# V's scratch rearranged by pair of heads, with its stores moved to SyncE, in a dilated-attention layer

## The chip, the cores and the metric

The kernel runs on the 8 cores of one Trainium2 chip. Every core runs the same program on its own 1024 tokens of the prompt (with the 2048 tokens before them, the halo) and on four sequences of the sample. The metric is device time in microseconds (us) of the slowest core.

## The reference

One layer of a decoder. `z = rms_norm(x) @ w_in` gives q, k, v, a gate ga, and u, vc, gb.

```python
q, k, v, ga, u, vc, gb = jnp.split(z, SPLITS, axis=-1)   # z: (B, T, 7168)
q, k = _rope(q, pos), _rope(k, pos)                      # 16 heads of 64
# attention: for (window, d) in ((128,1), (512,4), (2048,16)):
#   keys at distances 0, d, 2d, .., window; softmax of each
#   the three merged, weighted by their softmax denominators
oc = u * (tril(w_s) @ vc + b_s)                          # chunks of 128, 8 groups
y  = x + concat([oa * silu(ga), oc * silu(gb)]) @ w_out
return rms_norm(y, final_g), and k, v of the last 2048 tokens, k, v, vc of the sample
```

## The kernel before

All five instruction streams are written by hand and walk through two lists of events, `ORDERP` (projections) and `ORDERA` (attention); an engine does what an event holds for it, in that order, and waits on semaphores.

**Projections.** Tokens come in 25 blocks: 0 to 15 are the halo, 16 to 23 the core's own, 24 the 16 rows of the sample. For a block n, SyncE (SP) loads x (event `X`, L1364) and a rope table (L1367), ScalarE (ACT) and VectorE (DVE) normalise it (`S`, L843 and L1025), TensorE (PE) transposes it (`T`, L673), and ACT and DVE copy the halves of the result into `xnT` (L852, L1033). A projection tile k (event `N`, L689) is 16 matmuls of one block with 512 columns of w_in, into one of two PSUM banks, `nbank(k)`; it waits until tile k-2's bank is free (`s_natf`). There are 160 tiles. The first 100 are K (pieces 0 and 1) and V (pieces 2 and 3): tiles 0 to 31 are blocks 0 to 7 (20 to 31 all V), 32 to 79 the blocks 8 to 19 with four tiles each (two K, two V), 80 to 84 K of blocks 20 to 24 for piece 0, 85 to 89 for piece 1, 90 to 94 and 95 to 99 V. `order_p` builds the list: in the stretch of four tiles a block, a block is transposed every third tile from tile 35 to tile 77; block 24, the sample, comes just before tile 84, its own first one.

**A tile of V** (ACT, event `E`): 48 tiles of V go to the scratch `vscr` in DRAM. ACT waits until `vbf[v % 2]`'s last store has landed (`s_vs`), copies the bank to it in bf16 (L879), waits for its own copy, and issues the store (L881). For the blocks whose V is an output (16 to 24) it then copies the bank in float32 to one of three buffers `of` (L889) and issues that store (L892). Only after both is the bank freed (L893). The sample's V goes to `Vs` in two copies (L884), with the two heads of a pair swapped. The host swaps the heads of each pair in w_in's V columns, and swaps them back in the outputs.

**SyncE's order.** In `ORDERP` SP issues the loads of x and of the tables and the stores of K's output (L1376); after tile 99 it waits for all stores of V and K and then loads ln_g, ln_b and b_s (L1384 to L1386). GpSimd (POOL) issues all loads of weights (L1251, L1233, L1344) and of the cache (L1239, L1236), and multiplies in the rope (L1265).

**Attention.** 8 pairs of heads of 20 units each. For a unit, PE makes scores (L735), ACT takes the exponent (L938), DVE multiplies the mask (L1162), and three units later PE multiplies V (L755). Between them PE works off the gates' projection (L768). V of a pair is 37 blocks of 128 keys in `Vt`, 192 columns each: 128 of V, and 64 ones that give the denominators; before, GpSimd writes the ones once into `Vo` (L1278, L1279, event `PG` 0), and V is loaded beside them. SP loads the next pair's V in three parts (`load_v`), each once the units that read the old part are done: part 0 (16 blocks, L1349) after unit 3, part 1 (9 blocks, L1351) after unit 11, part 2 (12 blocks in three transfers, L1354) after unit 19. They are needed at the next pair's units 0, 4 and 12.

**Output.** w_out's matmuls (L828), residual, norm, stores.

## Time and profile before

| | |
|---|---|
| time of three runs | 1072.91 us median (1072.24 to 1074.81) |
| the profiled execution | 1074.49 us, its span on the slowest core 1072.9 us |
| spans of the 8 cores | 1047.5 to 1072.9 us |
| TensorE busy | 942.9 us of 1072.9 (88%) |
| DMA packets | 105787, of them 42432 under 512 bytes |
| stages of the slowest core | K and V to about 457, vc, u and q to about 665, attention to about 942, output to the end |

The span runs from the first to the last instruction of a core; the execution's time has 1.6 us more around it. The three runs of the time are others than the profiled one. A wait in the profile is time in which an engine had no work, with the operation that ended it. "Landing" is the time from a DMA's issue to the arrival of its last byte.

### The profile page before, as it was taken

How to read it: one execution, taken by the hardware profiler on the slowest of the kernel's cores; microseconds unless marked ns; L12 is line 12 of the kernel's file. 1: busy time of each engine (PE TensorE's matmuls, PEld its weight loads, DVE VectorE, ACT ScalarE, POOL GpSimd, SP SyncE). 2: the span in 40 equal slices, each digit the busy share in tenths (PEclk: the TensorE clock that was granted, in tenths of full speed). 3: DMA queues.
4: the chain of work that ended last, by engine and by line, in shares of the span. 5: the costliest groups of instructions: out<-in, count | busy, mean ns of one | idle time of the engine just before them, and what ended most of it. 6: DMA issues, size and time to landing. Idle time of an engine off the chain costs nothing.

```text
span 1072.9 us, 18780 instructions; the slowest of 8 cores (1047.5 to 1072.9 us)
## 1 busy us (share of the span) xinstructions
PE 942.9 (88%) x6223; PEld 515.5 (48%) x6288; DVE 541.4 (50%) x861; ACT 422.8 (39%) x704; POOL 216.5 (20%) x208
## 2 busy tenths in 40 slices
PE   1579999899999988989699999886968888999997
PEld 1235444455544433334366445564645666644443
DVE  2557303456557453047831476773655757624334
ACT  2444223344545412344422222564555646722112
POOL 0123201122224454022300442111111111100000
PEclk9989999999999989999989999997898989999999
DMA  9998012234344219930098194397996998735332
GB/s 224 198 223 173 18 40 67 99 99 137 108 135 134 81 48 194 184 74 1 8 168 129 24 135 67 57 154 125 170 165 118 161 161 158 122 117 195 149 132 83
DMA packets 105787, 129.64 MB, mean 121 GB/s; under 512 B 42432, under 2 KB 88768, under 8 KB 100288
## 3 DMA queue, kind: packets, MB, share of 16 engines
q0 software_dynamic: 45136, 55.62, 35.3%
q1 hardware_dynamic: 51280, 62.27, 19.5%
q10 hardware_dynamic: 9280, 10.56, 3.0%
q8 instruction: 54, 0.88, 0.3%
q14 instruction: 37, 0.30, 0.1%
HBM read 160.59 MB, written 23.40 MB: 171 GB/s over the span
## 4 chain that ended last, share of the span: by engine, by line
PE 63%; DMA 16%; DVE 8%; issue 5%; ACT 5%; POOL 1%; SPq 1%; ACTq 1%; DVEq 0%; POOLq 0%
PE ps L689 31%; PE ps L828 12%; DMA arena<-vscr 7%; PE ps L768 5%; DMA arena<-w_in 5%; PE ps L687 5%; PE ps L755 2%; PE ps L735 2%; DMA vscr<-arena 2%; PE ps L673 2%; DVE arena L1068 1%; PE ps L699 1%; DVE arena L1084 1%; SPq L1354 1%; DMA arena<-b_s 1%
## 5 line engine op out<-in xcount | busy, mean ns | idle before, releaser
L689 PE MATMUL ps<-arena 128*128 128x512 bf16 (+1 forms) x2122 | 490.9, 386 | 34.2 <-DMA arena<-w_in 10.1
L689 PEld LDWEIGHTS ps<-arena 128*128 128x128 bf16 (+1 forms) x2176 | 210.3, 99 | 281.7 <-issue 52.2
L1265 POOL TENSOR_TENSOR arena<-arena 128x512 f32<-128x512 f32 (+1 forms) x68 | 101.1, 1488 | 309.7 <-ACT arena L873 309.6
L768 PE MATMUL ps<-arena 128*128 128x344 bf16 (+1 forms) x704 | 140.1, 327 | 11.6 <-DVE arena L996 11.2
L938 ACT ACTIVATE arena<-ps 128x512 bf16<-128x512 f32 x160 | 95.5, 597 | 108.3 <-PE ps L735 107.2
L1054 DVE TENSOR_TENSOR arena<-arena 128x256 f32<-128x256 f32 (+1 forms) x68 | 65.8, 967 | 120.8 <-ACT arena L873 119.6
L828 PE MATMUL ps<-arena 128*128 128x512 bf16 (+1 forms) x565 | 123.8, 379 | 2.3 <-DVE arena L1158 1.7
L1162 DVE TENSOR_TENSOR arena<-arena 128x512 bf16<-128x512 bf16 x160 | 67.0, 423 | 74.0 <-ACT arena L938 72.6
L860 ACT ACTIVATE arena<-ps 128x512 bf16<-128x512 bf16 (+1 forms) x68 | 39.0, 574 | 152.4 <-PE ps L699 152.4
L755 PE MATMUL ps<-arena 128*128 128x128 bf16 (+2 forms) x736 | 66.4, 222 | 30.6 <-DMA arena<-vscr 21.5
L768 PEld LDWEIGHTS ps<-arena 128*128 128x128 bf16 x704 | 69.0, 102 | 46.9 <-issue 16.7
L828 PEld LDWEIGHTS ps<-arena 128*128 128x128 bf16 (+1 forms) x576 | 55.7, 97 | 70.2 <-issue 2.3
L755 PEld LDWEIGHTS ps<-arena 128*128 128x128 bf16 x736 | 50.7, 103 | 52.1 <-issue 34.7
L735 PE MATMUL ps<-arena 128*128 128x128 bf16 (+2 forms) x296 | 66.1, 300 | 2.8 <-ACT arena L938 2.1
L873 ACT ACTIVATE arena<-ps 128x512 f32<-128x512 f32 (+1 forms) x68 | 40.3, 593 | 63.5 <-PE ps L689 62.8
L1060 DVE TENSOR_TENSOR arena<-arena 128x512 bf16<-128x512 f32 (+1 forms) x68 | 52.0, 765 | 21.7 <-POOL arena L1265 10.6
L687 PE MATMUL ps<-arena 128*128 128x344 bf16 (+1 forms) x384 | 59.5, 319 | 1.8 <-ACT arena L902 1.8
L1025 DVE SCALAR_TENSOR_TENSOR arena<-arena 128x2048 bf16<-128x2048 f32 (+1 forms) x25 | 59.2, 2367 | 2.6
L1055 DVE TENSOR_TENSOR arena<-arena 128x256 f32<-128x256 f32 (+1 forms) x68 | 58.1, 854 | 0.0
L673 PE MATMUL ps<-arena 128*128 128x128 bf16 (+1 forms) x400 | 28.3, 228 | 31.7 <-DVE arena L1025 31.7
L843 ACT ACTIVATE arena<-arena 128x2048 bf16<-128x2048 f32 (+1 forms) x25 | 47.7, 1907 | 18.5 <-DMA arena<-x_halo 13.4
L972 ACT ACTIVATE arena<-arena 128x2048 f32<-128x2048 f32 x8 | 15.3, 1910 | 91.7 <-DVE arena L1204 91.7
(120 smaller groups left out, 827.7 us busy)
## 6 DMA issues: line engine op xcount, KB each, us to landing
arena<-w_in POOLq DMA_DIRECT2D x10, 2048.0 KB, 23.5
arena<-x_halo SPq DMA_DIRECT2D x16, 1024.0 KB, 8.4
arena<-x_own SPq DMA_DIRECT2D x16, 1024.0 KB, 5.0
arena<-w_in POOLq DMA_DIRECT2D x8, 1024.0 KB, 19.4
arena<-ckt POOLq DMA_DIRECT2D x16, 512.0 KB, 10.8
arena<-cvt POOLq DMA_DIRECT2D x16, 512.0 KB, 10.3
y_own<-arena SPq DMA_DIRECT2D x8, 1024.0 KB, 4.1
arena<-w_out POOLq DMA_DIRECT2D x13, 512.0 KB, 14.8
```

The lines of the kernel that those rows point to most:

```text
L687: ins = E.matmul(out=nbank(k)[:, 0:nt], lhsT=W[:, j, b * 128:(b + 1) * 128], rhs=xnT[:, j, t0:t0 + nt], start=(j == 0), stop=(j == 15))
L689: ins = E.matmul(out=nbank(k)[0:nt, :], lhsT=xnT[:, j, t0:t0 + nt], rhs=W[:, j, :], start=(j == 0), stop=(j == 15))
L735: ins = E.matmul(out=ps_unit(u)[:, c:c + 2 * nq].rearrange("p (e r i) -> p e r i", e=2, i=qs.shape[3]), lhsT=ks, rhs=qs, start=True, stop= ...
L755: ins = E.matmul(out=to, lhsT=Vo[:, 192 * vt + 128 * (1 - e):192 * vt + 128 * (1 - e) + 128], rhs=PTf[u % (LAG + 1)][:, pc].rearrange("p ( ...
L768: ins = E.matmul(out=gbank(g), lhsT=WG[w % 3][:, j, cs:cs + 128], rhs=xnT[:, j, t0:t0 + nt], start=(j == 0), stop=(j == 15))
L828: ins = E.matmul(out=po[0:nt, q * 512:(q + 1) * 512], lhsT=lh, rhs=rh, start=(j == 8), stop=(j == 7))
L938: E.activation(out=PTf[u % (LAG + 1)], in_=ps_unit(u), func=AF.Exp, scale=SCALE).then_inc(s_exp, 1)
L1025: E.scalar_tensor_tensor(out=xn[n % 2][0:nt, :], in0=xst[n % 2][0:nt, :], scalar=sm[0:nt, c0 + 3:c0 + 4], in1=gbc[0:nt, :], op0=ALU.mult, ...
L1054: E.tensor_tensor(out=tm4[0:nt, :, 0, :], in0=rw4[0:nt, :, 1, :], in1=SN, op=ALU.mult).then_inc(s_rtmp, 1)
L1055: E.tensor_tensor(out=tm4[0:nt, :, 1, :], in0=rw4[0:nt, :, 0, :], in1=SP, op=ALU.mult).then_inc(s_rtmp, 1)
L1162: E.tensor_tensor(out=PTf[u % (LAG + 1)], in0=PTf[u % (LAG + 1)], in1=unit_mask(u), op=ALU.mult).then_inc(s_pt, 1)
L1265: E.tensor_tensor(out=rt_.rearrange("p (h f) -> p h f", h=8)[0:nt], in0=raw_.rearrange("p (h f) -> p h f", h=8)[0:nt], in1=C, op=ALU.mult) ...
```

## The change

The scratch becomes `[8 pairs of heads, 3072 tokens, 192]`, and a row of it holds V of the pair's first head, 64 ones and V of the second head. `vbf` gets the ones' columns, set once by GpSimd at the program's start; ACT copies V around them. SP issues the stores, and ACT frees the bank when its copies are done. A load of V brings the ones with it. The heads are no longer swapped. The sample's block is transposed before tile 80 in place of before tile 84.

```diff
-            if k > FIRST_MID and (k - FIRST_MID) % 3 == 0 and st['t'] <= 24 and k < FIRST_MID + 48:
+            if k > FIRST_MID and (k - FIRST_MID) % 3 == 0 and st['t'] <= 24 and k <= FIRST_MID + 48:
                 build(st['t'])
...
-    vscr = nc.dram_tensor("vscr", [3072, 8 * 128], BF16, kind="Internal").ap()
+    vscr = nc.dram_tensor("vscr", [8, 3072, 192], BF16, kind="Internal").ap()
...
-        vbf = [A.bf(512) for _ in range(2)]
+        vbf = [A.bf(768).rearrange("p (h a c) -> p h a c", h=4, a=3) for _ in range(2)]
...
-        Vo = A.bf(37 * 192 + 64)
-        Vt = Vo[:, 64:].rearrange("p (m c) -> p m c", m=37)
+        Vt = A.bf(37 * 192).rearrange("p (m c) -> p m c", m=37)
...
                         if k in VSCR_OF:
                             v = VSCR_OF[k]
+                            if v == 0:
+                                E.wait_ge(s_v1, 2)
                             if v >= 2:
                                 E.wait_ge(s_vs[v % 2], 16 * (v // 2))
-                            E.activation(out=vbf[v % 2], in_=nbank(k), func=AF.Copy).then_inc(s_vbf, 1)
-                            E.wait_ge(s_vbf, v + 1)
-                            E.dma_start(out=vscr[n * 128:n * 128 + 128, cc:cc + 512], in_=vbf[v % 2]).then_inc(s_vs[v % 2], 16)
+                            E.activation(out=vbf[v % 2][:, :, 0:3:2, :], in_=nbank(k).rearrange("p (h e c) -> p h e c", h=4, e=2), func=AF.Copy).then_inc(s_vbf, 1)
+                            if k not in OWN_OF:
+                                E.wait_ge(s_vbf, v + 1)
+                                E.sem_inc(s_natf, 1)
                         else:
-                            for e in range(2):
-                                E.activation(out=Vs[0:16, cc:cc + 512].rearrange("p (h e c) -> p h e c", h=4, e=2)[:, :, e], in_=nbank(k)[0:16, :].rearrange("p (h e c) -> p h e c", h=4, e=2)[:, :, 1 - e], func=AF.Copy).then_inc(s_vsd2, 1)
+                            E.activation(out=Vs[0:16, cc:cc + 512], in_=nbank(k)[0:16, :], func=AF.Copy).then_inc(s_vsd2, 1)
+                            E.wait_ge(s_vsd2, 1 + p % 2)
                         if k in OWN_OF:
...
                             E.wait_ge(s_vf, OWNV.index(k) + 1)
+                            if k in VSCR_OF:
+                                E.wait_ge(s_vbf, v + 1)
+                            E.sem_inc(s_natf, 1)
                             dst = v_own[t0:t0 + 128, cc:cc + 512] if n < 24 else v_samp[:, cc:cc + 512]
                             E.dma_start(out=dst, in_=of[o % 3][0:nt, :]).then_inc(s_of[o % 3], 16)
-                        E.sem_inc(s_natf, 1)
...
         def gpsimd_program(E):
...
+            for q in range(2):
+                E.memset(vbf[q][:, :, 1, :], 1.0).then_inc(s_v1, 1)
...
-                        E.memset(Vo[:, 0:37 * 192].rearrange("p (m c) -> p m c", m=37)[:, :, 0:64], 1.0).then_inc(s_v1, 1)
-                        E.memset(Vo[:, 37 * 192:], 1.0).then_inc(s_v1, 1)
...
-                E.dma_start(out=Vt[:, 0:16, 0:128], in_=vscr[0:2048, cs].rearrange("(k r) c -> k r c", r=16)).then_inc(s_vin[0], 16)
+                E.dma_start(out=Vt[:, 0:16, :], in_=vscr[hp, 0:2048, :].rearrange("(k r) c -> k r c", r=16)).then_inc(s_vin[0], 16)
             elif part == 1:
-                E.dma_start(out=Vt[:, 16:25, 0:128], in_=vscr[1920:3072, cs].rearrange("(m p) c -> p m c", p=128)).then_inc(s_vin[1], 16)
+                E.dma_start(out=Vt[:, 16:25, :], in_=vscr[hp, 1920:3072, :].rearrange("(m p) c -> p m c", p=128)).then_inc(s_vin[1], 16)
             else:
                 for m in range(3):
-                    E.dma_start(out=Vt[:, 25 + 4 * m:29 + 4 * m, 0:128], in_=vscr[1536 + 512 * m:2048 + 512 * m, cs].rearrange("(k r) c -> k r c", r=4)).then_inc(s_vin[2], 16)
+                    E.dma_start(out=Vt[:, 25 + 4 * m:29 + 4 * m, :], in_=vscr[hp, 1536 + 512 * m:2048 + 512 * m, :].rearrange("(k r) c -> k r c", r=4)).then_inc(s_vin[2], 16)
...
         def sync_program(E):
...
+                    elif k in VSCR_OF:
+                        v = VSCR_OF[k]
+                        h4 = 4 * (p % 2)
+                        E.wait_ge(s_vbf, v + 1)
+                        E.dma_start(out=vscr[h4:h4 + 4, n * 128:n * 128 + 128, :].rearrange("h t c -> t h c"), in_=vbf[v % 2].rearrange("p h a c -> p h (a c)")).then_inc(s_vs[v % 2], 16)
```

The matmul of V in a unit reads `Vt[:, vt, 64 * e:64 * e + 128]` in place of a slice of `Vo`, and no longer waits for the ones.

## Rows read from the trace of the kernel before

**Rows 1.** The page's first line.
```profile
span 1072.9 us, 18780 instructions; the slowest of 8 cores (1047.5 to 1072.9 us)
```
**Rows 2.** Spans and granted TensorE clock by core.
```profile
core 2: 1072.9 us, clock 0.959
...
core 4: 1070.2 us, clock 0.961
```
**Rows 3.** Busy time by stage: PE, PEld, DVE, ACT, POOL, clock, DMA share, GB/s.
```profile
405.00:470.00 65.00, 59.42 (x270) 25.75 (x275) 12.55 (x18) 21.33 (x41) 12.71 (x10) 0.97 0.97 178
...
665.00:942.00 277.00, 227.76 (x2375) 161.63 (x2374) 174.57 (x399) 158.94 (x271) 40.80 (x84) 0.91 0.85 142
```
**Rows 4.** TensorE's waits: total us, times, longest us.
```profile
PE ps L755 <- DMA arena<-vscr: 21.5, 4, 8.6
...
PE ps L689 <- DVE arena L1033: 7.7, 2, 4.2
...
PE ps L689 <- ACTq L893: 6.3, 4, 2.6
```
**Rows 5.** Core 2 by period of attention, from one L1349 to the next.
```profile
711.95:757.32 45.37, 31.92 (x301) 21.72 (x299) 22.07 (x50) 20.03 (x35) 5.87 (x12) 0.77 0.86 141
...
786.14:829.08 42.94, 30.91 (x315) 21.43 (x315) 22.96 (x53) 19.90 (x35) 6.49 (x13) 0.84 0.78 139
...
857.40:896.46 39.06, 30.71 (x311) 21.91 (x311) 21.78 (x51) 19.71 (x33) 5.26 (x12) 0.83 0.93 159
...
sum 254.64, PE 211.54 PEld 150.88 DVE 158.16 ACT 147.34 POOL 40.27; mean PE 30.22 PEld 21.55 DVE 22.59 ACT 21.05 POOL 5.75
```
**Rows 6.** Core 1's same periods.
```profile
705.68:739.17 33.49, 28.30 (x301) 20.13 (x299) 21.93 (x50) 20.05 (x35) 6.05 (x12) 0.91 1.11 185
...
769.59:803.00 33.41, 27.97 (x315) 20.04 (x315) 22.32 (x52) 19.95 (x35) 6.49 (x13) 0.95 0.96 168
...
830.66:870.97 40.31, 28.91 (x315) 21.07 (x314) 22.12 (x51) 20.17 (x34) 5.28 (x12) 0.83 0.90 153
```
**Rows 7.** Core 4's SyncE: the first load of pair 1 and the first issue after attention.
```profile
684.34 0.52 SPq L1349 DMA_DIRECT2D arena<-vscr  x1
...
935.10 0.35 SPq L1402 DMA_DIRECT2D arena<-final_g  x1
```
**Rows 8.** DMA issues: count, KB each, median us to landing.
```profile
arena<-x_own SPq DMA_DIRECT2D x16, 1024.0 KB, 5.0
...
vscr<-arena ACTq DMA_DIRECT2D x48, 128.0 KB, 1.8
...
arena<-vscr SPq DMA_DIRECT2D x8, 512.0 KB, 20.7
```
**Rows 9.** Landing: L1354 from 540 to 600, L1354 from 670 to 942, L881 from 405.
```profile
DMA to landing us min/median/max: 12.2/15.0/15.5
...
DMA to landing us min/median/max: 4.0/12.7/25.7
...
DMA to landing us min/median/max: 5.6/8.5/10.2
```
**Rows 10.** Timeline: an ordinary K tile, then block 24's copy and tile 84.
```profile
374.12 3.62 PE L689 MATMUL ps<-arena 128*128 128x512 bf16 x15
...
382.07 0.22 DVE L1033 COPY arena<-ps 128x128 bf16<-128x128 bf16 x1
...
382.64 6.46 PE L689 MATMUL ps<-arena 128*16 128x512 bf16 x16 [4.19 <-DVE arena L1033]
```
**Rows 11.** Timeline of ACT: the copies to vbf of tiles 90 and 98.
```profile
412.35 0.59 ACT L879 ACTIVATE arena<-ps 128x512 bf16<-128x512 f32 x1
...
447.12 0.60 ACT L879 ACTIVATE arena<-ps 128x512 bf16<-128x512 f32 x1 [0.89 <-DMA vscr<-arena]
```
**Rows 12.** Timeline of GpSimd: the first weights, and the ones.
```profile
2.75 1.19 POOL L1251 DMA_DIRECT2D arena<-w_in  x1
...
608.65 2.07 POOL L1278 MEMSET arena<- 128x2368 bf16 x1
```

More of the change, by code:

```diff
@@ L720, in tensor_program @@
             E.wait_ge(s_natf, NT)
-            E.wait_ge(s_vsd2, 4)
+            E.wait_ge(s_vsd2, 2)
             E.wait_ge(s_mixd, 9)
@@ L741, in tensor_program @@
                         E.wait_ge(s_gf, NFIRST)
-                        E.wait_ge(s_v1, 2)
                     if u % 20 == 0 and hp >= 1:
@@ L754, in tensor_program @@
                         for n, (vt, pc, to) in enumerate(unit_values(u, e)):
-                            ins = E.matmul(out=to, lhsT=Vo[:, 192 * vt + 128 * (1 - e):192 * vt + 128 * (1 - e) + 128], rhs=PTf[u % (LAG + 1)][:, pc].rearrange("p (r i) -> p r i", i=to.shape[2]), start=(u % 20 == 0 and n < 2), stop=False, skip_group_check=True)
+                            ins = E.matmul(out=to, lhsT=Vt[:, vt, 64 * e:64 * e + 128], rhs=PTf[u % (LAG + 1)][:, pc].rearrange("p (r i) -> p r i", i=to.shape[2]), start=(u % 20 == 0 and n < 2), stop=False, skip_group_check=True)
                     ins.then_inc(s_pv, 1)
@@ L1346, in load_v @@
         def load_v(E, hp, part):
-            cs = slice(hp * 128, hp * 128 + 128)
             if part == 0:
-                E.dma_start(out=Vt[:, 0:16, 0:128], in_=vscr[0:2048, cs].rearrange("(k r) c -> k r c", r=16)).then_inc(s_vin[0], 16)
+                E.dma_start(out=Vt[:, 0:16, :], in_=vscr[hp, 0:2048, :].rearrange("(k r) c -> k r c", r=16)).then_inc(s_vin[0], 16)
             elif part == 1:
-                E.dma_start(out=Vt[:, 16:25, 0:128], in_=vscr[1920:3072, cs].rearrange("(m p) c -> p m c", p=128)).then_inc(s_vin[1], 16)
+                E.dma_start(out=Vt[:, 16:25, :], in_=vscr[hp, 1920:3072, :].rearrange("(m p) c -> p m c", p=128)).then_inc(s_vin[1], 16)
             else:
                 for m in range(3):
-                    E.dma_start(out=Vt[:, 25 + 4 * m:29 + 4 * m, 0:128], in_=vscr[1536 + 512 * m:2048 + 512 * m, cs].rearrange("(k r) c -> k r c", r=4)).then_inc(s_vin[2], 16)
+                    E.dma_start(out=Vt[:, 25 + 4 * m:29 + 4 * m, :], in_=vscr[hp, 1536 + 512 * m:2048 + 512 * m, :].rearrange("(k r) c -> k r c", r=4)).then_inc(s_vin[2], 16)
         def sync_program(E):
@@ L1515, in _cache_layout @@
     return np.ascontiguousarray(k).reshape(16, 128, 2048), np.ascontiguousarray(v).reshape(16, 128, 2048)
-def swap_heads(a):
-    return np.ascontiguousarray(a.reshape(-1, 8, 2, 64)[:, :, ::-1]).reshape(a.shape)
 _CACHE = {}
@@ L1531 @@
     cache_v = np.asarray(cache_v, f)
-    w_in2 = np.array(np.asarray(w_in, f)[0])
-    w_in2[:, C_V:C_V + 1024] = swap_heads(w_in2[:, C_V:C_V + 1024])
+    w_in2 = np.ascontiguousarray(np.asarray(w_in, f)[0])
     w_out2 = np.ascontiguousarray(np.asarray(w_out, f)[0])
@@ L1576 @@
     k_tail = np.concatenate([R[6]["k_own"], R[7]["k_own"]], 0).reshape(1, 1, 2048, 16, 64)
-    v_tail = swap_heads(np.concatenate([R[6]["v_own"], R[7]["v_own"]], 0)).reshape(1, 1, 2048, 16, 64)
+    v_tail = np.concatenate([R[6]["v_own"], R[7]["v_own"]], 0).reshape(1, 1, 2048, 16, 64)
     k_new = np.concatenate([R[c]["k_samp"].reshape(4, 4, 16, 64) for c in range(NCORES)], 0)[None]
-    v_new = np.concatenate([swap_heads(R[c]["v_samp"]).reshape(4, 4, 16, 64) for c in range(NCORES)], 0)[None]
+    v_new = np.concatenate([R[c]["v_samp"].reshape(4, 4, 16, 64) for c in range(NCORES)], 0)[None]
     vc_new = np.concatenate([R[c]["vc_samp"].reshape(4, 4, 1024) for c in range(NCORES)], 0)[None]
```

## The prediction

> **What bounds the kernel now.** The page first: the slowest core spans 1072.9 us [rows 1], and its engines are busy for less than that, so the question is where TensorE waits. The table of cores comes next, because the metric is the slowest: core 2 ends at 1072.9, core 4 at 1070.2 [rows 2]. Then the stages: TensorE is almost always busy while it projects, and in attention (665 to 942) it is busy for only 227.8 of 277 us, at a mean granted clock of 0.91 [rows 3]. Of its waits, three belong to what the change touches: 21.5 us in four waits of the matmul of V for V's load, 7.7 us in two for DVE's half of a transposed block, and 6.3 us in four for a bank of V that ACT hasn't freed [rows 4].
>
> How much the first wait costs is more than its 21.5 us, and the cores show it. I cut attention at the issues of part 0 of each load (L1349). Every second period of core 2 is long: 45.37, 42.94 and 39.06 us, clock 0.77, 0.84 and 0.83 [rows 5]. Core 1 does the same instructions in 33.49 and 33.41 us, clock 0.91 and 0.95, and only its third long period, the only one with a wait for V, takes 40.31 [rows 6]. So an odd period in which V is in time takes 33.45 us, and one with a late V loses the wait and, on top, matmuls at the lower of the two clock levels.
>
> **V's load.** A transfer of part 0 is 2048 runs of 256 bytes before (a row of the old scratch holds all heads, so each token's two heads are a run of their own). After, 16 tokens of a partition lie behind each other on both sides: 128 runs of 6144 bytes. Part 2 goes from 3 x 512 runs of 256 to 3 x 128 of 1536. Part 1 keeps 1152 runs, 384 bytes each. A pair's bytes grow by half. What does a long-run transfer cost here? The nearest row is x_own's load, 1024 KB in runs of 8 KB, which lands after 5.0 us (median), against 20.7 us for part 0's 512 KB in short runs [rows 8]. Part 0 is now 768 KB; above, its price is bounded by today's 20.7. Part 2 is what is late: its transfers land after 4.0 to 25.7 us [rows 9], and its deadline (12 units, over half of a 33 us period) is about 20 us off. With a quarter of the runs, and no backlog of 2048 runs of part 0 in front of or behind it, I take 6 to 10 us: in time with 10 us to spare. Part 1, with as many runs as now, isn't what the large waits stand for.
>
> So I set the three odd periods of core 2 to 33.45 us: 127.37 - 100.35 = 27.0 us less. The stage from the first of the seven issues to attention's end goes from 254.64 us [rows 5] to 227.6. What is late next in these periods is DVE's gate product and the accumulators' copies at the change of pairs; these waits are in core 1's 33.45 too, so they are paid for. Core 2 then ends at 1045.9. Core 4 starts the stage later, at 684.34, and has 1070.2 - 935.10 = 135.1 us behind it [rows 2, 7]: 684.34 + 227.6 + 135.1 = 1047.0. It becomes the slowest, so the metric gets 1072.9 - 1047.0 = **-25.9 us**. Bounds: -27 and more if the odd periods also lose their low clock; 0 if V stays late.
>
> **Block 24 four tiles early.** Now TensorE transposes the sample's block and tile 84 needs it at once; DVE's copy of 0.22 us stands behind a rope product in DVE's queue, TensorE waits 4.19 us, and the 16 matmuls after it take 6.46 us, at the lower clock, against 3.62 for an ordinary tile [rows 10]. Before tile 80 the same 16 transposes, two copies and no DMA are issued; the tile before is V, for which DVE has nothing, x of block 24 has been normalised some tiles earlier, and tiles 80 to 83 hide the copy. -4.19 - (6.46 - 3.62) = **-7.0 us**, on every core: each core's list has the same two waits for this copy [rows 4]. If the rope of the ten K tiles in a row (which now has no pause) falls behind, part of it comes back; I leave 2 us for that in the range.
>
> **V's stores.** 48 stores of 128 runs of 1 KB become 48 of 512 runs of 384 bytes. ACT loses an issue, and the bank is freed one issue earlier; that matters only where TensorE waits for it, 6.3 us in all [rows 4]. It moves to SP, behind loads of x and tables, and from block 16 on behind the stores of K, which wait for GpSimd's product. Behind a store in SP's queue stand the next x loads: in blocks 8 to 19 they now can't leave before the V tile ahead of them is copied. The list puts the load of block n+2 three tiles (11 us) before ACT squares it, so at least 10 us are left for a landing of 5.0 [rows 8]: 0. In front of it the worst case is the first V tile after ten K tiles, 2 us late, once.
>
> The price is the landing time L of a store, because `vbf` has two buffers: a tile's copy waits for the store of two tiles before. With tiles of 3.62 us and about 0.7 us from copy to issue, nothing waits while L is under 2 x 3.62 - 0.7 = 6.5 us. In quiet stretches a store lands in 1.8 us now [rows 8], and a V transfer of 512 runs in 4.0 at best [rows 9]: no wait with either. Tiles 90 to 98, though, run beside three loads of w_in, with a DMA share of 0.97 [rows 3]. There L is 8.5 us (median) now, in which the store also queues behind ACT's store of float32 V, and the eight tiles between the copies at 412.35 and 447.12 take 4.35 us each in place of 3.62: 5.8 us lost today [rows 9, 11]. After, L is between the 4.0 us of a quiet 512-run transfer (-5.8 us) and the 12.2 to 15.5 us of one in a loaded stretch [rows 9], which itself stood behind thousands of runs of its own queue: 8 x ((12.2 + 0.7)/2 - 4.35) = +17 us, at 15.5 us +30. A new store has SP's queue to itself and only 512 runs, so I take today's 8.5 us: **0**, between -5.8 and +17.
>
> A rule speaks against the stores. The Trainium skill (DMA: Bandwidth & Descriptors, Specifications) says that a transfer needs at least 512 bytes for line rate, and that below it the DMA engine reads, modifies and writes. By it the 384-byte writes would be slow on every store, which is what rival 4 below works out from rows; by the rows, V's 256-byte reads, 4736 runs a pair, still land within a period. No row here shows a write to DRAM under 512 bytes.
>
> **GpSimd.** Two memsets of 256 elements a partition before the first w_in load, which goes out at 2.75 us. The nearest row is 2368 elements in 2.07 us [rows 12]: 0.25 each, +0.5 us, as the start waits for that load. The ones of `Vo` go: 2.07 us in front of the gates' loads and of a rope product [rows 12]; the gates' loads have a whole piece's time, and of the product's delay I take a third as reaching TensorE: -0.7. Sum **-0.2 us**. The sample's copies on ACT (two in place of four) and the same matmuls of V with another slice: 0.
>
> **The sum.** -25.9 - 7.0 - 0.2 + 0 = -33.1 us. On the profiled span 1072.9 that is 1039.8, its own time 1074.49 - 33.1 = 1041.4; the median of the runs stands 1.6 below the profiled one, so 1072.91 - 33.1 = **1040 us**.
>
> **Rivals.**
> 1. *DMA fills up.* Attention's DMA share is 0.85 over 277 us [rows 3], 235 us of work; in 250 us it is 0.94. A cache, gate or V load can be late again. For: core 2's quiet periods are made of catching up after a wait. Against: core 1 held a share of 1.11 over a period without a wait for V [rows 6]. If one odd period in three, or two, still looks like core 1's third (+6.9 us each), it costs 7 to 14: about 1050.
> 2. *Stores late beside w_in.* L of 12.2 us in tiles 90 to 98: +17, 1057.
> 3. *The long runs don't form*, and a transfer still goes out as runs of 384 bytes for each token. V's load then gains nothing: 1040 + 25.9 = 1066. Nothing in the trace shows a copy of this shape; the packet count would tell.
> 4. *Stores of short runs are slow everywhere* (the other side). Tiles 20 to 31 are twelve V tiles in a row; if L is over 6.5 us there too, they wait. Cost: 6 x (L - 6.5) + 4 x (L - 8.0) us. It is slower than before from 36.3 us on, L = 10.8; at 12.2 us it gives +51, 1091. Against it: 1.8 us for 128 runs in quiet, and 4.0 for 512 short reads.
>
> **Chances.** Forecast 0.70 (its own range 1032 to 1046: stores -5.8, periods at 33 or better, up to rope +2 and stores +4), DMA fills up 0.12, stores beside w_in 0.07, no long runs 0.05, slow stores 0.06. The range 1030 to 1058 leaves out the last two, the upper ends of the middle two and a little below. What a measurement tells from no change is about 0.3%, 3.2 us. Faster by more than that: the first three and nearly all of the fourth, 0.92; same 0.03; slower 0.05.
>
> **What the profile of the changed kernel would show.** DMA packets down to about 85,000 from 105,787: 37,888 short ones of V's loads become about 13,300, and the stores' 6,144 become 24,576. The matmul of V's wait for vscr gone or under 2 us; L1349's successors landing in under 10 us; all odd periods 33 to 34 us with a clock over 0.9, and the cores' spans within 10 us of each other. No wait of 4.2 us before tile 84. The stores on SP, landing in 2 to 4 us in quiet and 6 to 10 beside w_in, with a similar spacing of the copies in tiles 90 to 98. Wrong it would be by a store's landing time over 10 us, by V transfers that still land after 20, or by a new wait of TensorE in attention for gates or cache.

## The result, and the profile after

The changed kernel takes 1064.38 us, median of five runs, against 1072.91 before. Without its two runs in which the cores of one die ran at a lower clock, the ratio is 0.9896 with a 95% interval of 0.9847 to 0.9944: about 11 us less. The forecast was 33 us less. The profiled execution took 1058.47 us.

The page of the changed kernel, its slowest core, first line and packets, and its DMA issues (count, KB each, median us to landing):

```profile
span 1056.9 us, 18829 instructions; the slowest of 8 cores (1043.2 to 1056.9 us)
...
DMA packets 99644, 137.64 MB, mean 130 GB/s; under 512 B 38336, under 2 KB 81600, under 8 KB 94144
...
vscr<-arena SPq DMA_DIRECT2D x48, 192.0 KB, 3.4
...
arena<-ckt POOLq DMA_DIRECT2D x16, 512.0 KB, 15.6
...
arena<-vscr SPq DMA_DIRECT2D x8, 768.0 KB, 11.2
arena<-vscr SPq DMA_DIRECT2D x24, 192.0 KB, 10.9
...
arena<-vscr SPq DMA_DIRECT2D x8, 432.0 KB, 18.9
```

The packet count, 99,644 against 105,787, shows that the long runs form: part 0, half as many bytes again, lands after 11.2 us in place of 20.7 [rows 8]. Part 1, still 1152 runs, takes 18.9 us, and it took 12.0 before.

TensorE's waits (total us, times, longest us), beside [rows 4]:

```profile
PE ps L688 <- ACTq L894: 11.3, 5, 4.9
...
PE ps L753 <- DMA arena<-vscr: 9.2, 2, 8.7
...
PE ps L780 <- DMA arena<-ckt: 3.2, 2, 2.4
PE ps L688 <- DVE arena L1036: 3.1, 1, 3.1
```

One of the two waits for DVE's copy is gone. The wait for V's load is 9.2 us in place of 21.5, a wait for the cache's K is new, and the wait for V's bank has risen from 6.3 to 11.3.

Busy time by stage, columns as in [rows 3]:

```profile
405.00:470.00 65.00, 53.48 (x224) 21.80 (x226) 4.04 (x9) 18.06 (x33) 5.14 (x5) 0.92 0.95 169
684.00:922.00 238.00, 203.76 (x2232) 147.06 (x2230) 158.08 (x363) 147.38 (x253) 40.58 (x83) 0.96 0.95 173
```

Attention is shorter and its clock is 0.96 in place of 0.91, but its DMA share is now 0.95. (Before, from the first load for pair 1 to attention's end, it was 0.88; the 0.85 of [rows 3] takes in some 20 us ahead of that.) In 405 to 470, which doesn't hold quite the same tiles in the two kernels, the clock fell from 0.97 to 0.92 and TensorE is busy 6 us less.

Attention of core 2 by period, cut at the first part of each load of V (L1351 here), beside [rows 5]:

```profile
683.58:712.13 28.55, 25.81 (x294) 18.84 (x293) 20.08 (x45) 19.51 (x34) 5.31 (x10) 1.00 0.79 135
712.13:745.25 33.12, 27.48 (x301) 19.77 (x299) 21.56 (x49) 20.09 (x35) 6.08 (x12) 0.95 1.03 189
745.25:774.08 28.83, 26.98 (x311) 19.66 (x307) 21.28 (x51) 19.66 (x34) 6.41 (x13) 1.00 1.09 189
774.08:810.84 36.76, 29.53 (x315) 20.58 (x315) 22.51 (x52) 20.08 (x35) 6.51 (x13) 0.91 1.03 180
810.84:849.83 38.99, 28.50 (x294) 20.04 (x293) 20.79 (x47) 19.60 (x34) 5.27 (x10) 0.87 0.93 158
849.83:880.47 30.64, 26.67 (x315) 19.84 (x314) 21.96 (x51) 19.94 (x34) 5.26 (x12) 1.00 1.07 205
...
sum 238.20, PE 203.96 PEld 147.19 DVE 158.17 ACT 147.36 POOL 40.58; mean PE 29.14 PEld 21.03 DVE 22.60 ACT 21.05 POOL 5.80
```

The three odd periods (the second, fourth and sixth from the first of these loads on) take 33.12, 36.76 and 30.64 us, 100.5 together, where the prediction had three times 33.45, 100.35: the sum fits, the single ones don't. But the fifth period now takes 38.99 us, and before it was one of the short ones:

```profile
829.08:857.40 28.32, 26.30 (x297) 19.02 (x295) 20.33 (x47) 20.09 (x35) 5.25 (x10) 1.00 1.08 162
```

Its wait, and the load that it was for (timeline: start us, us; then landing of part 1, L1353, from 670 to 925):

```profile
784.38 0.37 SPq L1353 DMA_DIRECT2D arena<-vscr  x1
...
820.17 0.59 PE L753 MATMUL ps<-arena 128*128 128x64 bf16 x8 [8.74 <-DMA arena<-vscr]
...
DMA to landing us min/median/max: 7.3/17.0/35.5
```

So part 1, issued at 784.4, landed 35.5 us later. The late transfer is mostly another one than before. In the old kernel, on core 2, the waits for V were for these (total us, times; part 1, L1351, then part 2, L1354):

```profile
  PE ps L755: 4.8, 1
...
  PE ps L755: 16.6, 3
```

In the changed kernel every wait for V, on every core, is for part 1.

In the stretch of V beside w_in's loads, ACT's copies into `vbf` of tiles 90, 92, 97 and 98, beside [rows 11], and the landing of the eight stores, beside the last row of [rows 9]:

```profile
404.89 0.59 ACT L879 ACTIVATE arena<-ps 128x512 bf16<-128x512 f32 x1
...
417.70 0.60 ACT L879 ACTIVATE arena<-ps 128x512 bf16<-128x512 f32 x1 [4.70 <-DMA vscr<-arena]
...
445.98 0.60 ACT L879 ACTIVATE arena<-ps 128x512 bf16<-128x512 f32 x1 [9.28 <-DMA vscr<-arena]
...
449.64 0.60 ACT L879 ACTIVATE arena<-ps 128x512 bf16<-128x512 f32 x1 [2.57 <-DMA vscr<-arena]
...
DMA to landing us min/median/max: 4.3/12.5/14.0
```

Tile 90 comes 7.5 us earlier than before, tile 98 comes 2.5 us later. The two profiled executions on core 2, by marks of ACT and SP (times in us):

| stretch | before | after | difference |
|---|---|---|---|
| start to tile 90's copy | 412.35 | 404.89 | -7.5 |
| to tile 98's copy | 34.77 | 44.75 | +10.0 |
| to ln_g's load (all stores landed) | 9.85 | 6.20 | -3.7 |
| to the first load for pair 1 | 226.14 | 227.74 | +1.6 |
| attention, to final_g's load | 254.64 | 238.20 | -16.4 |
| to the end | 135.15 | 135.12 | 0 |
| span | 1072.9 | 1056.9 | -16.0 |

### The profile page after: what moved, and what is told of

The parts are those of the page before. It is cut to its first block, busy times and chain, and to the rows that moved or that the text cites. A ratio compares the mean times of both kernels' runs of the same rounds, so it can differ in the third digit from the quotient of the medians.

```text
span 1056.9 us, 18829 instructions; the slowest of 8 cores (1043.2 to 1056.9 us)
## 1 busy us (share of the span) xinstructions
PE 932.9 (88%) x6224; PEld 510.8 (48%) x6288; DVE 543.6 (51%) x861; ACT 421.6 (40%) x702; POOL 216.3 (20%) x208
## 2 busy tenths in 40 slices
DMA packets 99644, 137.64 MB, mean 130 GB/s; under 512 B 38336, under 2 KB 81600, under 8 KB 94144
## 4 chain that ended last, share of the span: by engine, by line
PE 63%; DMA 18%; DVE 8%; issue 5%; ACT 5%; POOL 1%; DVEq 0%; ACTq 0%; SPq 0%; POOLq 0%
PE ps L688 33%; PE ps L826 12%; DMA arena<-vscr 5%; DMA arena<-w_in 5%; PE ps L686 5%; PE ps L766 4%; DMA vscr<-arena 4%; DMA arena<-ckt 2%; PE ps L753 2%; PE ps L734 2%; PE ps L672 2%; DVE arena L1071 1%; PE ps L698 1%; DMA arena<-b_s 1%; DVE arena L1087 1%
## 5 line engine op out<-in xcount | busy, mean ns | idle before, releaser
L688 PE MATMUL ps<-arena 128*128 128x512 bf16 (+1 forms) x2123 | 489.3, 385 | 36.4 <-ACTq L894 11.3
L766 PE MATMUL ps<-arena 128*128 128x344 bf16 (+1 forms) x704 | 136.1, 320 | 11.4 <-DVE arena L999 11.2
L941 ACT ACTIVATE arena<-ps 128x512 bf16<-128x512 f32 x160 | 95.5, 597 | 88.9 <-PE ps L734 87.5
L1057 DVE TENSOR_TENSOR arena<-arena 128x256 f32<-128x256 f32 (+1 forms) x68 | 70.4, 1035 | 112.1 <-ACT arena L871 109.8
L766 PEld LDWEIGHTS ps<-arena 128*128 128x128 bf16 x704 | 67.7, 100 | 44.7 <-issue 15.4
L753 PE MATMUL ps<-arena 128*128 128x128 bf16 (+2 forms) x736 | 64.1, 217 | 18.5 <-DMA arena<-vscr 9.2
L753 PEld LDWEIGHTS ps<-arena 128*128 128x128 bf16 x736 | 49.4, 101 | 38.1 <-issue 21.8
L734 PE MATMUL ps<-arena 128*128 128x128 bf16 (+2 forms) x296 | 63.9, 291 | 2.8 <-ACT arena L941 2.1
L686 PE MATMUL ps<-arena 128*128 128x344 bf16 (+1 forms) x384 | 59.0, 317 | 1.8 <-ACT arena L905 1.8
L1063 DVE TENSOR_TENSOR arena<-arena 128x512 bf16<-128x512 f32 (+1 forms) x68 | 49.2, 724 | 19.7 <-DVE arena L1058 11.1
L1058 DVE TENSOR_TENSOR arena<-arena 128x256 f32<-128x256 f32 (+1 forms) x68 | 58.2, 856 | 0.0
L841 ACT ACTIVATE arena<-arena 128x2048 bf16<-128x2048 f32 (+1 forms) x25 | 47.7, 1907 | 17.5 <-DMA arena<-x_halo 13.5
L879 ACT ACTIVATE arena<-ps 128x512 bf16<-128x512 f32 x48 | 28.6, 596 | 64.4 <-PE ps L688 35.2
## 6 DMA issues: line engine op xcount, KB each, us to landing
arena<-w_in POOLq DMA_DIRECT2D x10, 2048.0 KB, 24.9
arena<-cvt POOLq DMA_DIRECT2D x16, 512.0 KB, 11.5
```

Source lines behind the costliest of these rows:

```text
L686: ins = E.matmul(out=nbank(k)[:, 0:nt], lhsT=W[:, j, b * 128:(b + 1) * 128], rhs=xnT[:, j, t0:t0 + nt], start=(j == 0), stop=(j == 15))
L688: ins = E.matmul(out=nbank(k)[0:nt, :], lhsT=xnT[:, j, t0:t0 + nt], rhs=W[:, j, :], start=(j == 0), stop=(j == 15))
L734: ins = E.matmul(out=ps_unit(u)[:, c:c + 2 * nq].rearrange("p (e r i) -> p e r i", e=2, i=qs.shape[3]), lhsT=ks, rhs=qs, start=True, stop= ...
L753: ins = E.matmul(out=to, lhsT=Vt[:, vt, 64 * e:64 * e + 128], rhs=PTf[u % (LAG + 1)][:, pc].rearrange("p (r i) -> p r i", i=to.shape[2]), ...
L766: ins = E.matmul(out=gbank(g), lhsT=WG[w % 3][:, j, cs:cs + 128], rhs=xnT[:, j, t0:t0 + nt], start=(j == 0), stop=(j == 15))
L941: E.activation(out=PTf[u % (LAG + 1)], in_=ps_unit(u), func=AF.Exp, scale=SCALE).then_inc(s_exp, 1)
```

## The experiments

Two theories stood after this. *Stores:* the early transpose gives its 7 us, and V's stores, slower beside w_in because of their 512 runs, take it back. *Attention:* the long runs bring what they promised, but DMA work is full, and part 1 with its short runs is what comes too late in it. The rivals were SyncE's queue for the stores, and something other than run length for attention.

Each kernel ran on a chip with the kernel before beside it. Kernels 8 and 9 leave out loads, so that their y is not the layer's. The table has medians over the eight cores of one profiled execution each. "ln_g" is the time of its load (the end of V), "attention" runs from the first load for pair 1 to final_g's load; the waits are TensorE's totals for V's load and for V's bank. "Store" is the median landing of a store after 400 us on the slowest core; in 12 and 13 two stores of a tile count on one semaphore, and it is left out. Two executions of the changed kernel differ by 1.9 us in ln_g, 5.1 in the wait for V and 3.2 in that for the bank, so smaller differences than these tell nothing.

| kernel | ratio to before (95%) | ln_g | attention | wait V | wait bank | store |
|---|---|---|---|---|---|---|
| before | 1 | 454.4 | 248.9 | 16.9 | 4.5 | 8.5 |
| changed | 0.9896 (0.9847 to 0.9944) | 452.9 | 239.5 | 11.9 | 8.5 | 12.5 |
| changed, again | 0.9869 (0.9829 to 0.9909) | 454.8 | 238.7 | 6.8 | 11.7 | 12.0 |
| 1 early transpose alone | 0.9910 (0.9876 to 0.9943) | 449.0 | 248.5 | 17.5 | 4.6 | 7.9 |
| 2 stores on SP alone | 0.9973 (0.9938 to 1.0009) | 454.0 | 247.6 | 16.8 | 2.6 | 8.4 |
| 3 changed, stores on ACT | 0.9874 (0.9826 to 0.9922) | 454.8 | 242.0 | 8.3 | 11.0 | 11.2 |
| 4 changed, loads cut | 1.0014 (0.9984 to 1.0043) | 453.2 | 258.7 | 26.5 | 9.6 | 12.4 |
| 5 changed, store of 128 runs | 0.9977 (0.9935 to 1.0019) | 450.0 | 259.4 | 24.9 | 4.0 | 9.1 |
| 6 changed, four buffers | 0.9851 (0.9793 to 0.9909) | 453.5 | 242.9 | 13.0 | 1.0 | 16.4 |
| 7 changed, piece 6 late | 0.9804 (0.9745 to 0.9863) | 446.0 | 241.5 | 11.4 | 4.7 | 5.8 |
| 8 changed, w_out cut | 0.9706 (0.9635 to 0.9777) | 454.1 | 224.1 | 0 | 11.4 | 12.4 |
| 9 changed, part 1 cut | 0.9651 (0.9604 to 0.9698) | 452.6 | 223.4 | 0 | 9.7 | 12.3 |
| 10 changed, part 1 on ACT's queue | 0.9949 (0.9918 to 0.9980) | 453.1 | 251.4 | 22.1 | 10.3 | 12.1 |
| 11 = 7 and 10 | 0.9904 (0.9869 to 0.9940) | 447.2 | 249.8 | 21.5 | 5.6 | 6.2 |
| 12 = 7 and long runs for part 1 | 0.9731 (0.9696 to 0.9767) | 456.1 | 228.0 | 0 | 12.4 | |
| 13 = 12 and four buffers | 0.9618 (0.9565 to 0.9671) | 446.1 | 224.1 | 0 | 5.8 | |

**1. The early transpose alone.**

```diff
-            if k > FIRST_MID and (k - FIRST_MID) % 3 == 0 and st['t'] <= 24 and k < FIRST_MID + 48:
+            if k > FIRST_MID and (k - FIRST_MID) % 3 == 0 and st['t'] <= 24 and k <= FIRST_MID + 48:
```

> The kernel before with one edit: the sample's block is transposed before tile 80 in place of before tile 84. Theory (the early transpose gives back its whole stall, and the changed kernel lost it again in V's stores): tile 84 starts some 4.2 us earlier and takes 3.6 us in place of 6.5, tile 90's copy comes about 7 us earlier, and the whole time is 5 to 7 us shorter, ratio about 0.994. Rival (the stall only moves: the ten K tiles after it, or the stores of V beside w_in, use it up by themselves, without the new layout): the first loads of ln_g still go out at the old time and the ratio is 0.998 to 1.002.

The time fell by 0.9%, some 9.7 us, a little more than either number expected. Tile 84 in its timeline, beside [rows 10]:

```profile
380.81 3.62 PE L689 MATMUL ps<-arena 128*16 128x512 bf16 x16
```

No wait ahead of it and an ordinary 3.62 us; tile 90 is copied at 407.68 in place of 412.35, and ln_g goes out 5.4 us earlier by the cores' medians. This execution had reached tile 80 some 2 us later than the one before, so tile 90's 4.7 us understate the gain. From the start of tile 80 to that of tile 85 the old kernel takes 389.48 - 363.54 = 25.9 us; this one, with the block's transposes ahead of tile 80 counted in, takes 384.59 - 365.96 = 18.6:

```profile
363.54 10.52 PE L689 MATMUL ps<-arena 128*128 128x512 bf16 x47
...
389.48 3.40 PE L689 MATMUL ps<-arena 128*128 128x512 bf16 x15
```

```profile
365.96 0.55 PE L673 MATMUL ps<-arena 16*128 16x16 bf16 x16
...
384.59 3.62 PE L689 MATMUL ps<-arena 128*128 128x512 bf16 x16
```

That is 7.3 us; the term was right. The rest of the 9.7 is inside the interval. The changed kernel, with ln_g at 452.9, has given most of the gain back.

**2. The stores on SyncE alone** (scratch and loads of before).

```diff
-                            E.wait_ge(s_vbf, v + 1)
-                            E.dma_start(out=vscr[n * 128:n * 128 + 128, cc:cc + 512], in_=vbf[v % 2]).then_inc(s_vs[v % 2], 16)
+                            if k not in OWN_OF:
+                                E.wait_ge(s_vbf, v + 1)
+                                E.sem_inc(s_natf, 1)
...
+                            if k in VSCR_OF:
+                                E.wait_ge(s_vbf, v + 1)
+                            E.sem_inc(s_natf, 1)
...
-                        E.sem_inc(s_natf, 1)
...
+                    elif k in VSCR_OF:
+                        v = VSCR_OF[k]
+                        E.wait_ge(s_vbf, v + 1)
+                        E.dma_start(out=vscr[n * 128:n * 128 + 128, cc:cc + 512], in_=vbf[v % 2]).then_inc(s_vs[v % 2], 16)
```

> The kernel before with V's stores issued by SyncE and V's bank freed as in the changed kernel; scratch, runs of 1 KB and loads are those of before, block 24 too. Theory (the number of runs in a store makes it slow beside w_in, not its queue): a store of 128 runs on SyncE's queue lands beside w_in in at most today's 8.5 us, rather 6, TensorE's waits for ACT's bank fall from 6.3 us to 0 to 6, the time is 0 to 5 us shorter. Rival (the move to SyncE's queue is what makes the stores late, 12.5 us): landing 10 us or more, waits for the bank over 9 us, and the time 2 to 6 us longer.

Landing of the stores from 400 us on:

```profile
DMA to landing us min/median/max: 6.6/8.4/9.7
```

As before, to 0.1 us; the wait for the bank fell to 2.6 us. The move of the queue does no harm, and a gain is not shown: the interval of the ratio includes 1.

**3. The changed kernel with the stores on ACT's queue.**

```diff
+                            else:
+                                E.wait_ge(s_vbf, v + 1)
+                            E.dma_start(out=vscr[4 * (p % 2):4 * (p % 2) + 4, n * 128:n * 128 + 128, :].rearrange("h t c -> t h c"), in_=vbf[v % 2].rearrange("p h a c -> p h (a c)")).then_inc(s_vs[v % 2], 16)
...
-                    elif k in VSCR_OF:
...
-                        E.dma_start(out=vscr[h4:h4 + 4, n * 128:n * 128 + 128, :].rearrange("h t c -> t h c"), in_=vbf[v % 2].rearrange("p h a c -> p h (a c)")).then_inc(s_vs[v % 2], 16)
```

> The changed kernel with V's stores issued by ACT (behind its own stores of float32 V), the bank freed as in the changed kernel before the float32 store. Theory (run count): beside w_in the stores land in 12 us or more here too, the waits for the bank stay at 9 to 16 us, and the time is that of the changed kernel or up to 5 us more. Rival (queue): landing back to 8 or 9 us, waits for the bank 6 us, and the time 4 to 8 us shorter than the changed kernel's.

```profile
DMA to landing us min/median/max: 2.8/11.2/16.4
```

The stores are as late, the wait for the bank is 11.0 us, the time that of the changed kernel. The queue isn't the cause.

**4. The changed kernel with V's loads in short runs.**

```diff
-...rearrange("(k r) c -> k r c", r=16)).then_inc(s_vin[0], 16)
+...rearrange("(k r) c -> k r c", r=16), max_dma_last_dim=384).then_inc(s_vin[0], 16)
```

and the same for part 2.

> The changed kernel with V's loads cut into runs of 384 bytes (4736 a pair as before, but half as many bytes again). Leaves nothing out. Theory (the gain in attention is that of long runs): packets rise by about 24,000, waits for V's load return to 20 us or more, attention takes 250 to 265 us from pair 1's first load to final_g in place of 238, and the time is 12 to 25 us longer than the changed kernel's. Rival (the gain comes from something else, such as V's ones or the matmul's slice, or DMA is full by bytes and not by runs): attention stays within 5 us of 238.

```profile
DMA packets 124220, 137.64 MB, mean 127 GB/s; under 512 B 67008, under 2 KB 107200, under 8 KB 118720
```

The same bytes in 24,576 packets more: attention takes 258.7 us, 19 more, and nothing is left of the change's gain. The gain in attention is that of the long runs. Half as many bytes again in as many runs are slower than before, 258.7 against 248.9 us.

**5. A store of 128 runs with the same bytes.** The scratch's row holds four pairs side by side, and a load takes 192 columns of it.

```diff
-    vscr = nc.dram_tensor("vscr", [8, 3072, 192], BF16, kind="Internal").ap()
+    vscr = nc.dram_tensor("vscr", [2, 3072, 4 * 192], BF16, kind="Internal").ap()
...
+                        E.dma_start(out=vscr[h4 // 4, n * 128:n * 128 + 128, :], in_=vbf[v % 2].rearrange("p h a c -> p (h a c)")).then_inc(s_vs[v % 2], 16)
...
```

> The changed kernel with a scratch of two halves whose row holds four pairs side by side: a store is 128 runs of 1536 bytes with the same 192 KB, and V's loads are 4736 runs of 384 bytes a pair, as in the kernel whose loads were cut. Theory (runs make the store late, 512 of 384 bytes against 128): beside w_in the stores land in 8 to 10 us, waits for the bank are 3 to 6 us, ln_g is loaded 2 to 5 us earlier than in the changed kernel; attention 250 to 262 us, as with cut loads. Rival (bytes: 192 KB against 128): stores land in 12 us and the waits for the bank are 8 to 12 us.

```profile
DMA to landing us min/median/max: 4.9/9.1/11.4
```

192 KB in 128 runs of 1536 bytes land beside w_in after 9.1 us, in 512 runs of 384 after 12.5; the wait for the bank goes from 8.5 to 4.0 and ln_g is loaded 2.9 us earlier (4.8 earlier than in the changed kernel's second execution). Runs, not bytes, make the store late. Attention, with loads in 4736 short runs, is that of kernel 4.

**6. Four buffers for the last eight stores.** Two more stand where the norm's gain was, and GpSimd sets their ones.

```diff
+VB = [v % 2 if v < NV - 8 else v % 4 for v in range(NV)]
...
+        A.p = gbc_mark
+        vbf += [A.bf(768).rearrange("p (h a c) -> p h a c", h=4, a=3) for _ in range(2)]
...
```

> The changed kernel with four buffers for V's last eight stores (two more in the place of the norm's gain, which is no longer read by then), where it has two. Theory (beside w_in a store of 512 runs lands late but the queue can work on several; two buffers make ACT wait for it): TensorE's waits for the bank of 8 to 13 us fall to under 3, the loads of ln_g go out 3 to 6 us earlier, and the time is 3 to 7 us shorter than the changed kernel's. Rival (the DMA engines are full and a store's service time itself is over a tile's 3.6 us): landing grows to 20 us and more, ln_g is loaded no more than 2 us earlier, same time.

```profile
DMA to landing us min/median/max: 11.8/16.4/19.0
```

The wait for the bank is gone (1.0 us), yet ln_g is loaded no earlier: the stores land after 16.4 us and pile up at the end, where SP waits for all of them. TensorE's wait moves with it: ahead of vc's tiles, for ACT's work on their banks, it rises on core 7 from 5.4 to 13.2 us. The rival had it, though its landing of 20 us and more was too high: beside three loads of w_in more buffers alone gain nothing.

**7. Piece 6 of w_in twelve tiles later.** It is needed at tile 118 and was issued after tile 94, in the middle of the stores.

```diff
-            if k == LAST_OF_P[PREV_PIECE[q]] + 1:
+            if k == (LAST_OF_P[PREV_PIECE[q]] + 1 if q != 6 else LAST_OF_P[3] + 7):
```

> The changed kernel with the load of w_in's piece 6 issued 12 tiles later (after tile 106 in place of tile 94), when V's stores are done; it is needed at tile 118. Theory (the stores are late because loads of w_in fill the engines): the stores of tiles 95 to 98 land in under 8 us, waits for the bank fall by 3 to 8 us, ln_g to b_s land sooner too, and the time is 3 to 8 us shorter than the changed kernel's. Rival (the stores are slow by their short runs alone): landing and waits stay within 2 us and the time is the same.

```profile
DMA to landing us min/median/max: 2.1/5.8/11.0
```

The stores land after 5.8 us, ln_g is loaded at 446.0, 6.9 us earlier than in the changed kernel, and the ratio is 0.9804. Its interval overlaps the changed kernel's; the earlier ln_g is the surer sign. So the heavy traffic beside the stores is the second half of what makes them late.

**8. w_out's loads cut, and 9. part 1 cut.**

```diff
-                                E.dma_start(out=halves[q], in_=w_out_v[:, j, 1024 * q:1024 * q + 1024]).then_inc(s_wo[j], 16)
+                                E.dma_start(out=halves[q][:, 0:128], in_=w_out_v[:, j, 1024 * q:1024 * q + 128]).then_inc(s_wo[j], 16)
...
-                            E.dma_start(out=whole, in_=w_out_v[:, j, :]).then_inc(s_wo[j], 16)
+                            E.dma_start(out=whole[:, 0:128], in_=w_out_v[:, j, 0:128]).then_inc(s_wo[j], 16)
```

> The changed kernel with every load of w_out cut to 128 columns of each part, so most of w_out isn't loaded and y is not the reference's. Theory (attention's DMA work is full and the late V and cache loads come of that): without w_out's traffic the waits for V's and the cache's loads fall to under 3 us and attention takes 228 to 231 us from pair 1's first load of V to final_g, 10 us less than the changed kernel. Rival (part 1's 1152 short runs are late by themselves): a wait of 5 us or more for V's load stays on most cores and attention takes 234 us or more.

```diff
-                E.dma_start(out=Vt[:, 16:25, :], in_=vscr[hp, 1920:3072, :].rearrange("(m p) c -> p m c", p=128)).then_inc(s_vin[1], 16)
+                nm = 9 if hp == 0 else 1
+                E.dma_start(out=Vt[:, 16:16 + nm, :], in_=vscr[hp, 1920:1920 + 128 * nm, :].rearrange("(m p) c -> p m c", p=128)).then_inc(s_vin[1], 16)
```

> The changed kernel in which part 1 of V's load brings one of its nine blocks after pair 0 (pairs 1 to 7 keep pair 0's V in eight blocks, so y is not the reference's). It takes away 7168 of the 13,312 runs, and 22% of V's bytes. Theory (DMA work is full as a whole): waits for V and cache fall, but only to 3 to 8 us, attention takes 230 to 234 us. Rival (part 1's short runs are what is late): its own wait is gone and, as in all the changed kernel's cores the wait is for part 1, attention takes 227 to 229 us.

Landing of part 1 in attention, the changed kernel with w_out cut, then with part 1 cut:

```profile
DMA to landing us min/median/max: 3.6/10.7/22.4
```

```profile
DMA to landing us min/median/max: 6.6/7.6/8.9
```

Attention takes 224.1 and 223.4 us, less than any of the four expectations had, and the wait for V is 0 on the median core (with w_out cut, three cores keep 2.6 to 4.2 us). Either relief is enough: less traffic of others, or fewer of part 1's runs. So both halves of the theory hold together, and neither alone: part 1 comes late when the rest of attention's traffic runs beside it, and that traffic hurts only at part 1 and, little, at the cache. Kernel 9 takes away bytes with the runs; kernel 12 parts the two. The two floors are 3 to 4 us under the 227.6 that the prediction built from core 1's periods without a wait.

**10. Part 1 on ACT's queue, 11. with piece 6 late.**

```diff
+                    if u % 20 == 12 + LAG and u < 140:
+                        load_v(E, u // 20 + 1, 1)
...
-                if ev[0] == 'PV' and ev[1] < 140 and ev[1] % 20 in (3, 11, 19):
+                if ev[0] == 'PV' and ev[1] < 140 and ev[1] % 20 in (3, 19):
```

> The changed kernel with part 1 of V's load issued by ACT, on ACT's own queue, at the same point of the order. Theory (DMA work is full as a whole, and part 1 with its 1152 runs gets SyncE's turn only): on a queue of its own it gets a turn more, lands after 10 to 15 us in place of 17 to 20, waits for V fall to under 5 us and cache waits rise to 3 to 6; attention takes 232 to 238 us, the time is 0 to 5 us shorter. Rival (total work alone decides, whoever issues): V waits and attention's 239.5 us stay within 3 us.

> The late load of piece 6 and part 1 on ACT's queue together. Theory: the gains add, 7 us from the late load and 0 to 5 from the queue: ratio to before 0.976 to 0.981. Rival: part 1's queue gives nothing: ratio that of the late load alone, 0.980 to 0.982.

Both expectations missed, and both kernels are slower than the same ones without the move. Part 1 lands no sooner, and TensorE's waits for V at least double:

```profile
DMA to landing us min/median/max: 3.9/19.1/33.6
...
PE ps L753 <- DMA arena<-vscr: 24.0, 4, 11.3
```

The Trainium skill (DMA: Bandwidth & Descriptors, Queues, rings and completion order) has each DMA engine go round the queues that have work, which made me expect a turn more for a transfer on a queue of its own; these runs show none. What grew is the worst landing of each core: 30.1 to 39.5 us against 23.1 to 31.3 in the changed kernel on the same chip, with medians no higher. ACT issues part 1 at the same units, in the first pair 10.4 us after part 0 where SP took 10.1. Why a few landings get so much longer stays open.

**12. Long runs for part 1.** V of blocks 15 to 23 is stored a second time, into a scratch in which the nine rows of a partition lie behind each other.

```diff
+    vscr2 = nc.dram_tensor("vscr2", [8, 128, 9, 192], BF16, kind="Internal").ap()
...
+                        if n >= 15:
+                            E.dma_start(out=vscr2[h4:h4 + 4, :, n - 15, :].rearrange("h t c -> t h c"), in_=vbf[v % 2].rearrange("p h a c -> p h (a c)")).then_inc(s_vs[v % 2], 16)
...
+                E.dma_start(out=Vt[:, 16:25, :], in_=vscr2[hp]).then_inc(s_vin[1], 16)
```

> The late load of piece 6, and V of blocks 15 to 23 stored a second time by SyncE into a scratch in which a partition's nine rows for part 1 lie behind each other, so that part 1's load is 128 runs of 3456 bytes; 18 stores of 512 runs more. Theory (what is late in attention is part 1, by its many runs in full DMA work): waits for V fall under 3 us, attention takes 224 to 229 us; the second stores cost 3 to 8 us in tiles 90 to 98; together 5 to 11 us shorter than with the late load alone. Rival (bytes, not runs, fill the DMA): attention stays over 236 us and the kernel is 3 to 8 us longer than with the late load alone.

Landing of part 1 in attention:

```profile
DMA to landing us min/median/max: 8.3/9.4/11.5
```

As many bytes in a ninth of the runs land after 9.4 us and at most 11.5, where it was 17.0 and 35.5. No core waits for V any more, and attention takes 228.0 us. Its DMA share did not fall for that (core 2, columns as in [rows 3]):

```profile
683.75:913.46 229.71, 204.11 (x2232) 147.72 (x2231) 158.10 (x364) 147.69 (x252) 40.56 (x83) 0.96 1.00 178
```

It is 1.00, higher than the changed kernel's 0.95. So a high share alone does not make a load late here; it takes the many short runs too. The second stores cost 10 us before ln_g, more than expected; by the ratios the kernel is still some 8 us better than kernel 7.

**13. The same with four buffers.**

> The late load of piece 6, the second scratch for part 1, and four buffers for the last eight stores, together. Theory (with piece 6 out of the way the engines have room, and the wait of ACT for two buffers, 12 us with the second stores, is one of latency): waits for the bank under 4 us, ln_g loaded 3 to 7 us earlier than with two buffers, ratio to before 0.966 to 0.971. Rival (as in the four buffers alone, the stores' work only piles up ahead of ln_g): ratio 0.972 to 0.975.

Ratio 0.9618, the best of all, and below the expected range; the wait for the bank, 5.8 us, stayed above the expected 4. Two buffers were a limit here (12.4 us of wait with two, ln_g 10 us later), while in kernel 6 they were not. That piece 6, out of the way, leaves DMA time to use is the likely reason; no run has the late piece and four buffers without the second stores, so it isn't shown.

## Why the prediction was wrong, point by point

- **The early transpose, -7.0 us:** right. Tile 90 comes 7.5 us earlier in the changed kernel, and in kernel 1, 0.9% faster by this alone, tiles 80 to 84 take 7.3 us less.
- **GpSimd's memsets, +0.5 us:** they take 0.59 us together, and w_in's first load leaves 0.52 us later (3.27 for 2.75). Right. The -0.7 us for the ones of `Vo` was not measured apart.
- **V's stores, 0 us (between -5.8 and +17):** here it failed. The prediction took today's landing of 8.5 us for a store with four times the runs, on the ground that it would have SP's queue to itself. The queue counts for nothing (kernels 2 and 3), the runs count (kernel 5): 12.5 us, tiles at 5.6 us each in place of 4.35, +10 us. It lies between the given ends, where rival 2 had 12.2 us and +17 us. That rival's landing time was about right and its count was not: it had four turns of the two buffers between the copies of tiles 90 and 98, and there are three, of 12.8, 14.7 and 13.6 us, with a plain step of 3.7 at the end. Of the 10 us, 3.7 come back ahead of ln_g's load, which leaves 6.3. The rule that spoke against the stores (the Trainium skill, DMA: Bandwidth & Descriptors, Specifications: below 512 bytes no line rate) has the direction: with the same bytes, 384-byte writes land after 12.5 us and 1536-byte writes after 9.1 beside w_in; in quiet the changed kernel's stores take 2.2 us, and kernel 5's 1.9. Rival 4, slow stores everywhere, is out by that 2.2 us.
- **Attention, -27.0 us on core 2, -25.9 for the metric:** here it failed too. It was -16.4 on core 2, and -9.4 by the medians of the cores. That the long runs form and that no wait for part 0 or part 2 is left held. Their landing was put too low: part 0 takes 11.3 us (median in attention) in place of under 10, part 2 10.3 and up to 27.2 in place of 6 to 10. That the odd periods' sum came to 100.5 us for 100.35 is luck in part, with single ones from 30.64 to 36.76 for 33.45. The failing step is the sentence that part 1, "with as many runs as now, isn't what the large waits stand for", and with it that nothing else would be late: its landing went from 11.8 to 17.0 us (median) and 35.5 at worst, as attention's DMA share rose from 0.88 to 0.95 and its own bytes by half. It cost 10.6 us on core 2, all of it in the fifth period (38.99 for 28.32). That is rival 1, held at 0.12, in its size (7 to 14 us), but not in its place: it looked for a late load in an odd period and named the share as the cause, where kernels 8, 9 and 12 show that it takes part 1's many runs as well.
- **The packet count:** the prediction said about 85,000, but its own parts (105,787 - 37,888 + 13,312 - 6,144 + 24,576) give 99,643, and the page has 99,644. A slip in adding, which hid that the change takes away only 6% of all packets.
- **The metric as the slowest core:** the spans are 1043.2 to 1056.9 us; that they would come within 10 us of each other missed. The waits for V, all for part 1, range from 0.3 to 15.4 us by core.

Rivals 1 and 2 came true together, though the prediction held them to exclude each other: 1 at its price, 2 at 10.0 of its 17 us, of which 3.7 came back. On core 2 the forecast came to 27.0 + 7.0 + 0.2 = 34.2 us less, and 16.0 were measured; 10.6 are missing in attention, 6.3 around the stores, and 1.6 between ln_g's load and the first load for pair 1, which nothing here explains. By the ratio over the runs the gain is 11 us. Why it is less than the profiled span's 16 is not shown.

## What to carry to other kernels

A layout that makes reads long may make writes short: count the runs of both, and find the stretch in which each of them meets the heaviest other traffic, for in quiet little shows (2.2 against 1.9 us here). When a wait for one transfer goes away, the stage gets denser in DMA work and another transfer can come late; here it was the one left with the most runs. Ask for it by name before adding up the gain. A big load that is needed late should leave after the small ones that are needed now (here 7 us for one line).

## What the runs showed of the hardware that was not expected

- The same 432 KB land after 17.0 us in 1152 runs of 384 bytes and after 9.4 us in 128 runs of 3456, with a DMA share in attention of 0.95 and 1.00.
- Part 1 on ACT's queue landed no sooner than on SP's: 19.1 us against 18.6 in the changed kernel's second execution (medians, each on its slowest core).
- 512 runs of 384 bytes cost 0.3 us more than 128 runs of 1536 in quiet (2.2 against 1.9 us) and 3.4 us more beside a load of w_in (12.5 against 9.1).
